# One decoder layer on one core: a recurrence's decay moved from two VectorE operations per step into the step's matrix, and a job count moved to later experts

## The chip, the cores and the metric

The kernel runs on one core of one Trainium2 chip. The metric is the device time of one launch in microseconds, the median of several runs. The profile is one execution under the hardware profiler, and "span" is the time from its first to its last instruction.

## The reference, cut to what matters

One layer of a decoder trunk for 512 prompt tokens and 8 sample tokens: an input projection, a convolution branch (group A), an RWKV-7 recurrence (group B, 8 heads of 64), an output projection, and a mixture of 64 experts.

```
def wkv_scan(s0, r, w, k, v, a, b):
    # S_t = S_{t-1} diag(w_t) + (S_{t-1} a_t) b_t^T + v_t k_t^T ;  y_t = S_t r_t
    def step(s, inp):
        r_t, w_t, k_t, v_t, a_t, b_t = inp
        sa = jnp.einsum("bhvk,bhk->bhv", s, a_t)
        s = s * w_t[:, :, None, :] + sa[..., None] * b_t[:, :, None, :] + v_t[..., None] * k_t[:, :, None, :]
        return s, jnp.einsum("bhvk,bhk->bhv", s, r_t)
...
y, new_wkv = wkv_scan(wkv_state.astype(jnp.float32), rh, heads(decay), kh, vh, -kk, kk * ah)
...
h = jnp.einsum("btc,cd->btd", jnp.concatenate([c.astype(x.dtype), o_rw], axis=-1), lp["w_out"])
x = layer_norm(ALPHA * x + h, lp["ln1_g"], lp["ln1_b"])
f = moe(...)            # sigmoid router, 8 of 64 experts per token, each a SwiGLU of width 256
x = layer_norm(ALPHA * x + f, lp["ln2_g"], lp["ln2_b"])
```

## The kernel before

All order is written out by hand, one program per engine, joined by semaphores; every engine works strictly through its own list. There are three blocks in time: `prepare` (projection of the columns, decays, keys, the small triangular systems), `recur_and_mix` (the recurrence, output projection, first layer norm, router, shared expert), and `experts`, whose five programs are called at the end of the block of `recur_and_mix`.

**The recurrence.** The 512 tokens are cut into NCH = 16 chunks of L = 32; TM = 4 blocks `j` hold CM = 4 chunks each, and groups `g` hold two chunks. The state lies as 128 partitions (two heads of 64 keys) by 4 x 64 values, in a ring of 8 copies, `state`. One step n turns copy n into copy n + 1:

- TensorE's `moves_of(g)` makes, for the two chunks of a group, a 64 x 64 matrix per head (`p_move[..., 0, ...]`, L1446) and the keys-by-values part (`p_move[..., 1, ...]`, L1451 and L1456). ScalarE copies both to `moves` in SBUF (`copy_moves`, L1734, semaphore `move_taken`).
- TensorE's `step(n)` (L1467) multiplies each head's matrix with the old state into PSUM `pst`, and signals `step_done`.
- VectorE's loop over n does `new = old * decay` (L2036, `m.chunk_decay`), `new = new + moves[..., 1]` (L2038), then other work that was spread over the steps by hand, and last `new = new + pst` (L2071), which signals `state_ready`. `step(n + 1)` waits for it.

The other work of VectorE in these steps is mainly the taps of the causal convolution (`Taps.take`, L165 and L167, three per step up to step 9 and 19 ahead of step 0), the state of the sample tokens, and pieces of the group norm (`centre`, `squares`, `invert`, `finish_out`). TensorE has, between the steps, `push` (L1395, L1402), `solve_push` (L1411), `moves_of`, `reads` (L1429), `outputs` (L1480, L1486, L1489), two late columns of the projection (`late_column`, L1594), `gates` (L1511, L1512) and small transposes. GpSimd clears used semaphores at the block's start and makes two constants; it has no other work in the recurrence.

**The experts.** For each expert q the order on TensorE is gate and up of expert q + 1 (`gate_up`, L2370), then down of expert q (`down`, L2398). The input of an expert is gathered by GpSimd and transposed by VectorE (`turn_pieces`, L2355, signals `x_ready`), two experts ahead. VectorE's loop over q: `place_pieces`/`place_weights` for expert q + 4, `turn_pieces` for q + 2, `gate_mul` for q + 1, `weigh_dve` for q, a membership test for q + 8 (`build_in_group`, L910), and, while q < 4, one of four parts of `count_jobs`, which counts how many overflow jobs there are (a token list longer than CAP = 96); the result is read only after the last expert. Weights go through six slots: the load of gate and up for expert q is issued when `gate_up` of expert q - 6 is over.

## Time and profile before

| | |
|---|---|
| median of 3 runs | 1088.68 us (1083.4, 1088.68, 1090.51) |
| profiled execution, its own time | 1090.93 us |
| its span | 1089.2 us |
| TensorE matmul busy | 1027.5 us, 94% of the span |
| VectorE busy | 704.0 us, 65% |
| GpSimd busy | 320.0 us, 29% |
| mean granted TensorE clock | 0.967 of full speed |

The profiled execution took 1.7 us more than its span. The recurrence stands at about 222 to 335 us, the experts at about 464 to 1049 us. "Granted clock" is the share of full TensorE speed that was granted; 1.0 is 2.4 GHz and 0.5 is 1.2 GHz. A float32 matmul of the source shows as two records (x16 stands for 8 matmuls).

### The profile page before, as it was taken

How to read it: one execution, taken by the hardware profiler on the slowest of the kernel's cores; microseconds unless marked ns; L12 is line 12 of the kernel's file. 1: busy time of each engine (PE TensorE's matmuls, PEld its weight loads, DVE VectorE, ACT ScalarE, POOL GpSimd, SP SyncE). 2: the span in 40 equal slices, each digit the busy share in tenths (PEclk: the TensorE clock that was granted, in tenths of full speed). 3: DMA queues.
4: the chain of work that ended last, by engine and by line, in shares of the span. 5: the costliest groups of instructions: out<-in, count | busy, mean ns of one | idle time of the engine just before them, and what ended most of it. 6: DMA issues, size and time to landing. Idle time of an engine off the chain costs nothing.

```text
span 1089.2 us, 32852 instructions
## 1 busy us (share of the span) xinstructions
PE 1027.5 (94%) x14462; PEld 743.0 (68%) x14463; DVE 704.0 (65%) x1541; ACT 225.3 (21%) x468; POOL 320.0 (29%) x328
## 2 busy tenths in 40 slices
PE   7999999888879999999999999999999999999985
PEld 6877887676654457677777777777777777777742
DVE  0789969689766686988655565556555655555315
ACT  2145512122446312010111111111111111111113
POOL 2000010000000001346444444454445454544310
PEclk9999999789868999999999999999999999999997
DMA  7221232250047438589999999999999999999954
GB/s 226 78 59 39 58 66 76 42 161 7 17 159 268 130 130 322 225 337 336 389 385 387 378 383 391 385 387 387 386 386 392 392 390 386 387 383 382 366 173 164
DMA packets 92156, 283.04 MB, mean 260 GB/s; under 512 B 22591, under 2 KB 49728, under 8 KB 67173
## 3 DMA queue, kind: packets, MB, share of 16 engines
q1 hardware_dynamic: 74685, 243.55, 57.8%
q0 software_dynamic: 16384, 34.14, 12.4%
q10 hardware_dynamic: 944, 3.24, 0.8%
q8 instruction: 114, 1.87, 0.7%
q14 instruction: 29, 0.24, 0.1%
HBM read 260.93 MB, written 36.65 MB: 273 GB/s over the span
## 4 chain that ended last, share of the span: by engine, by line
PE 66%; DVE 9%; issue 2%; ACT 2%; DMA 1%; SPq 0%; POOLq 0%; DVEq 0%
PE ph L2370 32%; PE ph L2398 21%; PE ph L1553 3%; PE ph L1571 2%; DVE w_exp L167 2%; PE ph L1696 1%; PE pst L1467 1%; DMA scr_f<-arena,row 1%; PE pz_late L1511 1%; PE pz_late L1512 1%; PE pt L1486 0%; PE pz_late L1594 0%; DVE w_exp L2347 0%; PE pst L1546 0%; PE pt L921 0%
## 5 line engine op out<-in xcount | busy, mean ns | idle before, releaser
L2370 PEld LDWEIGHTS ph<-arena,w_exp 128*64 128x64 f32 x8192 | 341.6, 139 | 52.9 <-issue 48.3
L2370 PE MATMUL ph<-arena,w_exp 128*64 128x96 f32 x8192 | 353.5, 247 | 3.7 <-DVE arena L2355 3.7
L965 POOL DMA_INDIRECT x_area<-scr_x,piece_row x192 | 195.9, 1020 | 245.6 <-PE ph L2370 105.2
L2398 PE MATMUL ph<-w_exp,arena 128*96 128x512 f32 x512 | 235.1, 602 | 1.2 <-DVE arena L2388 1.2
L511 PE MATMUL pz<-w_exp 128*128 128x260 f32 x672 | 156.7, 391 | 0.3 <-ACT w_exp L326 0.3
L2398 PEld LDWEIGHTS ph<-w_exp,arena 128*96 128x96 f32 x512 | 78.2, 162 | 110.4 <-issue 102.2
L511 PEld LDWEIGHTS pz<-w_exp 128*128 128x128 f32 x672 | 128.3, 194 | 22.7 <-issue 2.7
L2416 DVE TENSOR_SCALAR arena<-ph,row_weight 96x512 f32<-96x512 f32 x64 | 47.8, 747 | 140.6 <-PE ph L2398 140.6
L2425 POOL DMA_INDIRECT scr_f<-arena,row x64 | 98.8, 1544 | 67.6 <-issue 41.2
L2379 ACT ACTIVATE arena<-ph 128x192 f32<-128x192 f32 x64 | 21.1, 330 | 414.8 <-PE ph L2370 407.8
L2355 DVE STREAM_TRANSPOSE arena<-x_area 128x768 f32<-128x768 f32 x64 | 104.2, 1628 | 0.5 <-DMA x_area<-scr_x,piece_row 0.5
L167 DVE SCALAR_TENSOR_TENSOR w_exp<-arena,w_exp 128x512 f32<-128x512 f32 x120 | 90.0, 750 | 3.8
L2386 DVE TENSOR_TENSOR arena<-arena,ph 128x192 f32<-128x192 f32 x64 | 22.5, 351 | 95.6 <-ACT arena L2379 95.6
L2408 ACT ACTIVATE arena<-ph,row_weight 96x512 f32<-96x512 f32 x64 | 43.7, 682 | 107.5 <-PE ph L2398 107.5
L1571 PE MATMUL ph<-w_exp 128*128 128x512 f32 x128 | 56.9, 596 | 0.0
L1571 PEld LDWEIGHTS ph<-w_exp 128*128 128x128 f32 x128 | 23.7, 190 | 28.8 <-issue 28.4
L943 DVE TENSOR_SCALAR piece_row<-found 32x3 uint32<-32x3 f32 x240 | 39.2, 163 | 4.4
L952 DVE COPY row_weight<-found 32x2 f32<-32x2 f32 x180 | 37.8, 210 | 3.1
L797 POOL COPY w_exp<-w_exp 128x8 f32<-128x8 f32 x4 | 2.6, 654 | 125.2 <-DVE w_exp L715 125.2
L910 DVE TENSOR_TENSOR arena<-slot_index,position 128x480 bf16<-128x480 f32 x60 | 38.4, 644 | 0.0
L1364 POOL MEMSET arena<- 128x64 f32 x1 | 0.2, 151 | 112.7 <-PE ph L1583 112.7
L1356 POOL MEMSET arena<- 128x128 f32 x1 | 0.2, 204 | 110.0 <-PE ph L1411 110.0
(385 smaller groups left out, 1039.6 us busy)
## 6 DMA issues: line engine op xcount, KB each, us to landing
w_exp<-in_exp_up_dram SPq DMA_DIRECT2D x64, 1024.0 KB, 26.8
w_exp<-in_exp_down_dram SPq DMA_DIRECT2D x64, 1024.0 KB, 28.6
w_exp<-in_exp_gate_dram SPq DMA_DIRECT2D x64, 1024.0 KB, 23.3
w_exp<-in_w_in_dram SPq DMA_DIRECT2D x22, 512.0 KB, 3.7
w_exp<-in_x_prompt_dram SPq DMA_DIRECT2D x8, 512.0 KB, 5.2
w_exp<-in_w_out_dram SPq DMA_DIRECT2D x2, 2048.0 KB, 11.4
w_exp<-scr_f SPq DMA_DIRECT2D x8, 512.0 KB, 5.4
x_area<-scr_x,piece_row POOLq DMA_INDIRECT x192, 6.5
```

Source lines behind the costliest of these rows:

```text
L167: self.ch.link(self.nc.vector.scalar_tensor_tensor(out, u, w, out, ALU.mult, ALU.add))
L511: last = nc.tensor.matmul(banks(pz[0:w, c % 2, :])[:, b, :], m.w_col[:, c % WB, k, 0:w], halves(m.x_t[:, k, :])[:, b, :], start=(k == 0), ...
L910: nc.vector.tensor_tensor(m.members[:, e], m.slot_index[:].unsqueeze(1).broadcast_to([P, NT, CAP]), src.unsqueeze(2).broadcast_to([P, NT, ...
L943: last = nc.vector.tensor_scalar(m.piece_row[32 * quad:32 * (quad + 1), s, :], m.found[rows, :, 0], float(QUADS), float(QUADS * TT + quad) ...
L965: nc.gpsimd.indirect_dma_start(m.x_pieces[:, s, r, :], None, m.scr_x1.rearrange("t (q c) -> (t q) c", q=QUADS), bass.IndirectOffsetOnAxis( ...
L1571: last = nc.tensor.matmul(ph[0:n, i % 2, c * 512:(c + 1) * 512], lhs, w_out[c][:, kw, :], start=(part == 0 and k == 0), stop=(part == 1 an ...
L2355: nc.vector.transpose(x_list_t[:, s % 2].rearrange("p k (r t) -> p r k t", r=RUNS), m.x_pieces[:, s].rearrange("p r (c k) -> p r k c", k=K ...
L2370: last = nc.tensor.matmul(pgu[64 * half:64 * half + 64, s % 2, (2 * part + j) * CAP:(2 * part + j + 1) * CAP], w[job.slot][:, k, f0:P * ha ...
L2398: last = nc.tensor.matmul(pyl[0:CAP, c, :], hid[:, s % 2, j, :], m.expert_down[job.slot][:, j, c * 512:(c + 1) * 512], start=(j == 0), sto ...
L2408: nc.scalar.activation(y_list[:, s % 2, 0:512], pyl[0:CAP, 0, :], ACT.Copy, scale=row_weight[0:CAP, job.l, 1:2]).then_inc(y_act, 1)
L2416: nc.vector.tensor_scalar(y_list[:, s % 2, 512:1024], pyl[0:CAP, 1, :], row_weight[0:CAP, job.l, 1:2], None, ALU.mult).then_inc(y_dve, 1)
L2425: nc.gpsimd.indirect_dma_start(m.scr_f[s % 2], bass.IndirectOffsetOnAxis(ap=row[:, job.l:job.l + 1], axis=0), y_list[:, s % 2, :], None, b ...
```

## The change

1. The decay goes into the matrix. GpSimd writes, for each chunk n, a diagonal matrix per head from an identity `eye` and `chunk_decay` (`place_decay`, 128 x 256, DIAGS = 3 buffers laid over `m.table_rows`; buffer n % 3 is free when the group that used it is made). In `moves_of` TensorE adds it: four 64 x 64 matmuls of `ident` with `decay_diag` per `i`, ahead of those of L1446, which now accumulate (`start=False`). `moves_of` waits for `decay_placed`.
2. VectorE does one operation per step, `new = moves[..., 1] + pst`. The waits for `y_done` and `move_taken` move to it.
3. `count_jobs` runs at q = 9 to 12 instead of q = 0 to 3.
4. The semaphore `ln_loaded` is dropped; its two loads count on `loaded`.

```
+                def place_decay(n):
+                    if n >= DIAGS:
+                        pool.wait_ge(move_done, (n - DIAGS) // 2 + 1)
+                    nc.gpsimd.tensor_tensor(decay_diag[:, n % DIAGS, :].rearrange("p (i c) -> p i c", i=CT),
+                                            eye.unsqueeze(1).broadcast_to([P, CT, N]),
+                                            m.chunk_decay[:, :, n:n + 1].broadcast_to([P, CT, N]), ALU.mult).then_inc(decay_placed, 1)
+                for n in range(DIAGS):
+                    place_decay(n)
                 for spent in m.spent:
                     pool.sem_clear(spent)
                 pool.sem_inc(spent_cleared)
-                ch = Chain(pool, m.pool_step, m.pool_count)
+                for n in range(DIAGS, NCH):
+                    place_decay(n)
                 pool.wait_ge(w2_done, TM)
...
+                    pe.wait_ge(decay_placed, 2 * g + 2)
                     for i in range(CT):
+                        for h in (2 * i, 2 * i + 1):
+                            for c in range(2):
+                                nc.tensor.matmul(p_move[rows(h), c, 0, i, :], m.ident[rows(h), rows(h)],
+                                                 decay_diag[rows(h), (2 * g + c) % DIAGS, i * N:(i + 1) * N], start=True, stop=False)
...
-                                nc.tensor.matmul(p_move[rows(h), c, 0, i, :], w1[q, hc], m.b_rows[q, j, hc], start=True, stop=True)
+                                nc.tensor.matmul(p_move[rows(h), c, 0, i, :], w1[q, hc], m.b_rows[q, j, hc], start=False, stop=True)
...
                 for n in range(NCH):
                     j, c = n // CM, n % CM
-                    old, new = state[:, n % RING], state[:, (n + 1) % RING]
-                    dve.wait_ge(state_ready, n + 1)
-                    if n + 1 >= RING:
-                        dve.wait_ge(y_done, (n + 1 - RING) // CM + 1)
-                    ch.link(tt(new, old, m.chunk_decay[:, :, n:n + 1].broadcast_to([P, CT, N]), ALU.mult))
-                    dve.wait_ge(move_taken, n // 2 + 1)
-                    ch.link(tt(new, new, moves[:, (n // 2) % SETS, n % 2, 1].rearrange("p (i n) -> p i n", i=CT), ALU.add))
+                    new = state[:, (n + 1) % RING]
...
+                    if n + 1 >= RING:
+                        dve.wait_ge(y_done, (n + 1 - RING) // CM + 1)
+                    dve.wait_ge(move_taken, n // 2 + 1)
                     dve.wait_ge(step_done, n + 1)
-                    tt(new, new, pst[:], ALU.add).then_inc(state_ready, 1)
+                    tt(new, moves[:, (n // 2) % SETS, n % 2, 1].rearrange("p (i n) -> p i n", i=CT), pst[:], ALU.add).then_inc(state_ready, 1)
...
+    COUNT_AT = 9
...
-            if q < 4:
-                count_jobs(q)
+            if COUNT_AT <= q < COUNT_AT + 4:
+                count_jobs(q - COUNT_AT)
```

On TensorE, before: the start of `moves_of(1)`, the group of chunks 2 and 3, up to its wait and its first rows (names are output<-moving, stationary).

```order
L1446 MATMUL ph<-w_exp,arena 64x64 [waits move_taken]
L1446 MATMUL ph<-w_exp,arena 64x64 x3
L1451 MATMUL ph<-w_exp 64x64 x4
L1456 MATMUL ph<-w_exp 64x64 x4
L1446 MATMUL ph<-w_exp,arena 64x64 x4
```

On TensorE, now, the same place.

```order
L1462 MATMUL ph<-table,ident 64x64 [waits decay_placed,move_taken]
L1462 MATMUL ph<-table,ident 64x64 x3
L1468 MATMUL ph<-w_exp,arena 64x64 x4
L1473 MATMUL ph<-w_exp 64x64 x4
L1478 MATMUL ph<-w_exp 64x64 x4
L1462 MATMUL ph<-table,ident 64x64 x4
```

Four matmuls (L1462) stand ahead of every twelve, 16 per group and 128 in all, and the group's first one waits for GpSimd too.

On VectorE, before: step 1 of the recurrence.

```order
L2036 TENSOR_TENSOR x_area<-x_area 128x256 [waits state_ready]
L2038 TENSOR_TENSOR x_area<-x_area,w_exp 128x256 [waits move_taken,vector_step]
L167 SCALAR_TENSOR_TENSOR w_exp<-arena,w_exp 128x512 [waits vector_step] x3
L1996 TENSOR_TENSOR arena<-w_exp,arena 128x1024 [waits vector_step]
L1997 TENSOR_REDUCE arena<-arena 128x16 [waits vector_step]
L2071 TENSOR_TENSOR x_area<-x_area,pst 128x256 [waits step_done,vector_step]
```

On VectorE, now, the same step.

```order
L167 SCALAR_TENSOR_TENSOR w_exp<-arena,w_exp 128x512
L167 SCALAR_TENSOR_TENSOR w_exp<-arena,w_exp 128x512 [waits vector_step] x2
L2018 TENSOR_TENSOR arena<-w_exp,arena 128x1024 [waits vector_step]
L2019 TENSOR_REDUCE arena<-arena 128x16 [waits vector_step]
L2090 TENSOR_TENSOR x_area<-w_exp,pst 128x256 [waits step_done,move_taken,vector_step]
```

The two operations at the step's start are gone; the last one now adds `moves` to `pst`.

On VectorE, now, between the membership test of q = 9 and the transposition for expert 12: the end of the first part of the count, which stood between experts 0 and 3 before.

```order
L2570 SCALAR_TENSOR_TENSOR cnt<-ones,cnt 128x64 [waits vector_step]
L2572 TENSOR_TENSOR arena<-cnt,job_index 128x2752 [waits vector_step]
L943 TENSOR_SCALAR piece_row<-found 32x3 [waits added0,vector_step]
L943 TENSOR_SCALAR piece_row<-found 32x3 x3
L952 COPY row_weight<-found 32x2 x3
L954 TENSOR_SCALAR row<-row_weight 96x1 [waits vector_step]
L2375 STREAM_TRANSPOSE arena<-x_area 128x3x8x32 [waits bonus_in,gathered0]
```

What moved is the block of the count; the operations around it are the same in number and order.

## Rows read from the trace of the kernel before

**Rows 1.** The page: the chain that ended last, and TensorE in it.

```profile
PE 66%; DVE 9%; issue 2%; ACT 2%; DMA 1%; SPq 0%; POOLq 0%; DVEq 0%
```

**Rows 2.** Timeline of VectorE in the recurrence: start, duration, line, names, [idle before, releaser].

```profile
244.25 0.42 DVE L2036 TENSOR_TENSOR x_area<-x_area 128x256 f32<-128x256 f32 x1
244.71 0.42 DVE L2038 TENSOR_TENSOR x_area<-x_area,w_exp 128x256 f32<-128x256 f32 x1
245.16 2.33 DVE L167 SCALAR_TENSOR_TENSOR w_exp<-arena,w_exp 128x512 f32<-128x512 f32 x3
...
268.98 0.41 DVE L2071 TENSOR_TENSOR x_area<-x_area,pst 128x256 f32<-128x256 f32 x1
...
327.06 0.40 DVE L2071 TENSOR_TENSOR x_area<-x_area,pst 128x256 f32<-128x256 f32 x1
```

**Rows 3.** Who waited for whom, 222 to 340 us: total, times, longest.

```profile
DVE x_area L2071 <- PE pst L1467: 13.4, 4, 5.8
PE pst L1467 <- issue: 5.2, 2, 3.9
PE pst L1467 <- DVE x_area L2071: 4.2, 3, 1.7
```

**Rows 4.** Timeline of TensorE: a step; later the start of a group, a step, outputs.

```profile
257.86 0.68 PE L1467 MATMUL pst<-x_area,w_exp 64*64 64x64 f32 x16 [1.51 <-DVE x_area L2071]
...
263.78 0.34 PE L1446 MATMUL ph<-w_exp,arena 32*64 32x64 f32 x8
...
265.34 0.68 PE L1467 MATMUL pst<-x_area,w_exp 64*64 64x64 f32 x16
265.95 0.34 PE L1480 MATMUL pt<-x_area,w_exp 64*32 64x64 f32 x16
266.22 0.31 PE L1486 MATMUL pt<-w_exp 32*32 32x64 f32 x8
```

**Rows 5.** Timeline of TensorE at the lower clock: a step and what follows.

```profile
285.48 1.12 PE L1467 MATMUL pst<-x_area,w_exp 64*64 64x64 f32 x16
286.53 0.46 PE L1480 MATMUL pt<-x_area,w_exp 64*32 64x64 f32 x16
```

**Rows 6.** Stretches: window, length, busy of each engine (instructions), granted clock, DMA.

```profile
222.00:269.00 47.00, 40.72 (x1196) 31.20 (x1196) 44.48 (x68) 11.74 (x22) 0.00 (x0) 0.89 0.31 96
269.00:328.00 59.00, 46.09 (x1526) 34.77 (x1527) 43.50 (x84) 24.06 (x59) 0.83 (x4) 0.79 0.26 86
284.00:288.00 4.00, 3.79 (x111) 3.22 (x117) 3.83 (x7) 1.01 (x1) 0.00 (x0) 0.50 0.01 4
```

**Rows 7.** Timeline: GpSimd operations and VectorE operations beside them, 430 to 449 us.

```profile
430.19 1.28 POOL L1366 TENSOR_TENSOR arena<-arena 128x520 f32<-128x520 f32 x1 [19.03 <-ACT arena L1896]
430.47 1.08 DVE L2136 TENSOR_TENSOR arena<-arena 128x40 f32<-128x40 f32 x1
...
448.56 0.74 POOL L1374 TENSOR_TENSOR arena<-arena 128x260 f32<-128x260 f32 x1 [2.27 <-ACT arena L1903]
```

**Rows 8.** Timeline of VectorE in the experts: the count's first operation, what follows it, the transposition.

```profile
482.60 0.22 DVE L2546 MEMSET cnt<- 128x192 f32 x1
...
488.68 0.87 DVE L943 TENSOR_SCALAR piece_row<-found 32x3 uint32<-32x3 f32 x4
...
490.27 1.56 DVE L2355 STREAM_TRANSPOSE arena<-x_area 128x768 f32<-128x768 f32 x1
```

**Rows 9.** The chain that ended last, 491 to 508 us: start, duration, what.

```profile
491.88 6.77 PE ph L2370 x128
498.65 3.60 PE ph L2398 x8
502.26 5.44 PE ph L2370 x128
```

**Rows 10.** Who waited in the experts, 455 to 560 us.

```profile
PE ph L2370 <- DVE arena L2355: 3.7, 1, 3.7
```

**Rows 11.** Loads of gate weights, 900 to 1000 us; last column: issue to landing.

```profile
w_exp<-in_exp_gate_dram SPq DMA_DIRECT2D x11, 1024.0 KB, 35.5
```

More of the change, by code:

```diff
@@ L1062, in recur_and_mix @@
         p_sum = ph[:, 1, :]
+        DIAGS = 3
+        decay_diag = m.table_rows[:, 0:2 * DIAGS * CT * N].bitcast(F32).rearrange("p (s n) -> p s n", s=DIAGS)
+        eye = m.position[:].rearrange("p e i -> p (e i)")[:, 0:N]
         w_out = m.w_out_half
@@ L1132, in recur_and_mix @@
         move_taken = sem("move_taken")
+        decay_placed = sem("decay_placed")
         step_done = sem("step_done")
@@ L1159, in recur_and_mix @@
         x_loaded = m.x_again_loaded
-        ln_loaded = sem("ln1_loaded")
         sh_loaded = sem("sh_loaded")
@@ L1282, in _ @@
                 sp.wait_ge(state_ready, NCH + 1)
-                sp.dma_start(ln_g[:], m.vec["ln1_g"].broadcast_to([P, D])).then_inc(ln_loaded, 16)
-                sp.dma_start(ln_b[:], m.vec["ln1_b"].broadcast_to([P, D])).then_inc(ln_loaded, 16)
+                sp.dma_start(ln_g[:], m.vec["ln1_g"].broadcast_to([P, D])).then_inc(loaded, 16)
+                sp.dma_start(ln_b[:], m.vec["ln1_b"].broadcast_to([P, D])).then_inc(loaded, 16)
                 sp.dma_start(sh_w[1], m.sh_up.rearrange("(k p) n -> p k n", p=P)).then_inc(sh_loaded, 16)
@@ L1350, in _ @@
             def _(pool):
+                ch = Chain(pool, m.pool_step, m.pool_count)
+                ch.link(nc.gpsimd.tensor_tensor(eye, m.ident[:, 0:N], m.ident[:, N:2 * N], ALU.add))
+                def place_decay(n):
[6 more added lines that the diff above has]
+                    place_decay(n)
                 for spent in m.spent:
@@ L1654, in _ @@
                 turn(1)
-                pe.wait_ge(loaded, 16 * 2)
+                pe.wait_ge(loaded, 16 * 4)
                 logits(0)
@@ L2120, in _ @@
                 nc.vector.tensor_copy(before_b[:], before[:])
-                dve.wait_ge(ln_loaded, 32)
+                dve.wait_ge(loaded, 16 * 4)
                 dve.wait_ge(o_ready, NT)
@@ L2127, in _ @@
                 dve.wait_ge(scores_ready, 1)
-                dve.wait_ge(loaded, 16 * 2)
+                dve.wait_ge(loaded, 16 * 4)
                 ch.link(nc.vector.tensor_tensor(sel[:], scores[:], router_b[:].unsqueeze(1).broadcast_to([P, NT, E]), ALU.add))
```

## The prediction

> **What bounds the kernel now.** I read the chain that ended last first: two thirds of it are TensorE, 9% VectorE [rows 1]. So the question for a change that takes work from VectorE is where those 9% lie. A good part lies in the recurrence. In its first half, from 222 us to the end of the closing add of step 4 at 269.4 us, VectorE runs nearly without a break: 19 taps, then step after step, each a scale, an add, other work and the closing add [rows 2]. It is busy for 44.5 of 47 us there [rows 6]. In the second half the closing add waits for TensorE four times, 13.4 us in all, while TensorE waited for the closing add three times, 4.2 us in all: 1.51 us at 256 us, the other 2.7 us at steps 13 and 14, at 320 to 325 us [rows 3, 4]. TensorE's further idle time is "issue" in the middle of blocks, the longest 3.9 us inside a step [rows 3]. TensorE's clock is not full either: its mean is 0.89 in the first half and 0.79 in the second, with stretches at 0.50, which is 1.2 GHz, such as 284 to 288 us [rows 6]; they follow pauses of TensorE. So the second half is TensorE's. After the recurrence nothing depends on it but through its end: what it gains or loses is carried to the end of the kernel, as long as the experts' weights follow (below).
>
> The experts are TensorE's, 9.04 us each (5.44 + 3.60), with one wait for VectorE early on [rows 9, 10].
>
> **Part 1, VectorE's two operations.** From one start to the next L2036 and L2038 take 0.46 us each (244.25, 244.71, 245.16) [rows 2]. Thirty-two of them are 14.6 us of VectorE's time: 4.6 us in steps 0 to 4, where VectorE is last, 10.1 us in steps 5 to 15, where mostly TensorE is last and the gain is only a longer wait. Exceptions are steps 13 and 14, whose 2 x 0.91 = 1.8 us of 2.7 us of TensorE's waits come back.
>
> **Part 2, GpSimd's sixteen writes.** The nearest row is a GpSimd tensor operation of 128 x 260, 0.74 us; these are 128 x 256 [rows 7]. TensorE hardly waits for them: the first three come at 222 us and are needed at 232.6 us, and of each later group one is left to write after the group before, beside reads or a step. But they cost VectorE. While GpSimd's 128 x 520 operation ran from 430.19 to 431.47 us, VectorE's 128 x 40 operation with two inputs in SBUF, which began at 430.47, lasted 1.08 us, to 431.55; by its size it would be some 0.2 us [rows 7]. It stood still until GpSimd was through. Nearly all of VectorE's work in the first half has two inputs in SBUF (taps, products for the sample state). Writes of chunks 0 to 10 fall before 269 us, eleven; I take ten as blocking (one meets a reduction or the closing add): 10 x 0.74 = +7.4 us. So the first half becomes 7.4 - 4.6 = **+2.8 us**, not a gain. Without any blocking it would be about -1 us: TensorE's two groups ahead of step 0 grow (part 3), so that step 0 would not gain and only the steps after it would. The five writes of the second half fall mostly where VectorE waits anyway.
>
> The Trainium skill, "SBUF — State Buffer", section "SBUF: two separate sides", says that the port pair which VectorE and GpSimd share is an exclusive lock held for a whole instruction, also against a VectorE operation with two SBUF inputs when GpSimd reads SBUF. By that rule, the trace agrees: 1.08 us beside 1.28 us. It speaks against this change.
>
> **Part 3, TensorE's 128 matmuls.** None with this shape and order is in the trace. The nearest is a step: 8 matmuls of 64 x 64 from 265.34 to 265.95 us, 76 ns each at full clock, and from 285.48 to 286.53 us, 131 ns each, at half [rows 4, 5]. Cheap bound: the 64*32 form of L1480, 8 in 0.27 us, 34 ns [rows 4]. Dear bound: in a step, heads alternate between the two halves of the array, here two in a row use the same quarter; if this forbids all overlap, twice the step's price, 152 ns. I take the step's price, being the same shape: 16 x 76 = 1.2 us per group, 2.1 us at half clock. In the first half four groups add 4.9 us to TensorE, which has 1.5 us of waits there and VectorE's later end to hide in; VectorE stays last at most steps, and I add nothing. In the second half four groups, two of them at half clock: 2 x 1.2 + 2 x 2.1 = 6.6 us on the path, less the 1.8 us of part 1: **+4.8 us**.
>
> Recurrence: 2.8 + 4.8 = **+7.6 us**. Bounds: with 34 ns 2 x 0.66 + 2 x 1.3 = 3.9 us less in the second half; with 152 ns about 6.6 us more in the second half and 4 us more in the first (TensorE last there too). Instruction supply: TensorE's "issue" gaps were some 14 us in this block for about 5,450 records of both kinds; 512 more would give 1.3 us by proportion, or none, since these are slow instructions. In the range only.
>
> **Part 4, the count.** Its first part takes from 482.60 to 488.68 us, 6.1 us, and pushes the transposition to 490.27. TensorE waits 3.67 us, and the gate-and-up that follows takes 6.77 us instead of 5.44 behind that pause [rows 8 to 10]. Both go: -5.0 us. The same 6.1 us at q = 9 meets a VectorE that has idle time, but enough? From the end of the weighing on: weighing 0.66, test 0.57, count 6.08, indices and weights 1.59 (488.68 to 490.27), transposition 1.57: 10.5 us, against 9.04 us until TensorE needs it. So TensorE waits 1.5 us there, with up to 1.3 us of slower matmuls behind it: +1.5 to +2.8 us. The three other parts, 3 us each, leave 7.4 us and fit. Net **-3.0 us** (bounds -3.5 and -2.2).
>
> Can the experts keep a gain? Loads of weights take 35.5 us to land late in the experts, while a slot is filled some 48 us (five periods and a down) before use [rows 11]. There are 12 us of room, so both gains and losses ahead of the experts reach the end.
>
> Dropping `ln_loaded` costs nothing: the loads it merges with are issued earlier on the same queue.
>
> **The sum.** 7.6 - 3.0 = +4.6 us on the profiled execution: 1090.9 + 4.6 = 1095.5 us. That execution stands 2.2 us over the median, so against the median of the runs: 1088.7 + 4.6 = **1093 us**.
>
> **Rivals.**
> (a) The clock holds (faster side). With the new matmuls TensorE has fewer and shorter pauses in the second half. What half clock costs now is half of the time spent at it: 284 to 290 us (2.8), 305.7 to 316.5 us (5.4), 324.7 to 333 us (4): 12 us, of which VectorE's own chain would leave some 8. If it went, the recurrence would be 7.6 - 8 - 1.8 (the new matmuls' own half clock) = -2 us, the whole -5 us: 1084 us; without blocking 1080. Against it: the long "issue" pauses come in the middle of blocks and stay, and blocking makes VectorE later, so pauses too. Its point of decision is whether 284 to 290 us shows 1.0. Chance 0.15.
> (b) The new matmuls do not overlap (slower side): 152 ns each, 2.4 to 4.2 us per group. Second half 13.2 instead of 6.6 us, first half +4 us: +15 us in the recurrence, 1088.7 + 15.2 = about 1101 to 1104 us. For it: order of heads; against: even these use only a quarter of the array each, and other rows show neighbours overlapping. It decides from about 120 ns per matmul. Chance 0.17.
> (c) No blocking: GpSimd's writes slip in between. First half -1 instead of +2.8: 1089 us. Against it is the one row above. Chance 0.18.
> (d) The count gives back all it took, through lower clock and a queue of late transpositions over q = 9 to 12: 1096 us. Chance 0.1.
>
> **How the numbers follow.** My forecast has 0.4. All cases but (b) end between 1080 and 1097 us; (b) reaches 1104. I leave out the ends of (a) and (b), 2 in 10: 1082 to 1101 us. One per cent, about what this kernel's measurement can tell from no change, is 10.9 us: 1077.8 to 1099.6. Faster by more: only (a) with (c) and cheap matmuls, 0.05. Slower by more: (b) and part of the stall by instruction supply, 0.17. Within: 0.78.
>
> **What would show it.** GpSimd: 16 operations of about 0.75 us or more in 222 to 300 us; taps beside them at 1.5 instead of 0.76 us. The closing add of step 4 at about 272 us. L1462 in fours at 0.3 us; groups 2.6 to 2.8 us at full clock instead of 1.56. The closing add of step 15 some 7 us later than 327. In the experts no wait at q = 1, one of about 1.5 us for the transposition of expert 12. I would be wrong if the taps keep their 0.76 us, if the clock stays at 1.0 from 280 us on, or if L1462 takes over 120 ns per matmul.

## The result, and the profile after

| | before | after |
|---|---|---|
| median of 42 runs each, us | 1089.68 | 1092.27 |
| lowest to highest, us | 1082.94 to 1095.74 | 1087.01 to 1101.83 |
| profiled execution, us | 1090.9 | 1094.03 |
| its span, us | 1089.2 | 1092.3 |
| VectorE busy, us | 704.0 | 690.0 |
| last closing add of the recurrence, counted from the block's first VectorE operation, us | 104.7 | 114.5 |

The ratio of after to before is 1.0028, with a 95% interval of 1.0015 to 1.0042: 3.1 us slower (1.6 to 4.6). VectorE lost 14 us of work and the kernel became slower.

The block of the recurrence begins at 222.34 us in the trace of before and at 223.74 us in that of after, behind code that is the same; over all the traces of this study that start varies from 221.0 to 225.6 us. So times in the recurrence are compared below from that start on.

The page of after, the chain that ended last, by engine (before: [rows 1]):

```profile
PE 70%; DVE 5%; ACT 2%; issue 1%; DMA 1%; POOL 0%; SPq 0%; POOLq 0%; DVEq 0%
```

VectorE's 9% of the chain became 5%, TensorE's 66% became 70%.

Timeline of VectorE after (start, duration, line, names, [idle before, releaser]), which answers to [rows 2]: the first taps, the closing adds of steps 0, 4 and 15.

```profile
223.74 0.27 DVE L2048 MEMSET x_area<- 128x256 f32 x1 [0.41 <-PEq L279]
...
224.15 1.06 DVE L167 SCALAR_TENSOR_TENSOR w_exp<-arena,w_exp 128x512 f32<-128x512 f32 x1
...
249.08 0.42 DVE L2090 TENSOR_TENSOR x_area<-w_exp,pst 128x256 f32<-128x256 f32 x1 [3.71 <-ACT w_exp L1756]
...
273.13 0.42 DVE L2090 TENSOR_TENSOR x_area<-w_exp,pst 128x256 f32<-128x256 f32 x1 [2.96 <-PE pst L1489]
...
338.27 0.40 DVE L2090 TENSOR_TENSOR x_area<-w_exp,pst 128x256 f32<-128x256 f32 x1
```

The closing add of step 0 already waits, 3.71 us, for ScalarE's copy of the group's matrices (L1756), and that copy waits for TensorE's group. It comes 3.9 us later than before (25.3 us from the block's start against 21.4). In steps 1 to 3, where VectorE is last, each step is 1.04 us shorter, so that the closing add of step 3 is only 0.8 us late. That of step 4 waits again, 2.96 us, for TensorE, and comes 2.8 us later than before (49.4 us against 46.6); that of step 15 comes 9.8 us later.

Who waited for whom after, 222 to 345 us (total, times, longest), which answers to [rows 3]:

```profile
DVE x_area L2090 <- PE pst L1489: 15.5, 4, 5.9
DVE x_area L2090 <- ACT w_exp L1756: 15.0, 3, 8.6
...
PE pst L1489 <- DVE x_area L2090: 1.4, 2, 0.7
```

VectorE's waits ahead of the closing add grew from 13.4 to 30.5 us: 17 us, more than the whole 14.6 us of the two operations taken out. TensorE's waits for the closing add fell from 4.2 to 1.4 us.

Timeline of TensorE after at full clock, answering to [rows 4]: the start of a group (first of its four blocks), the second block, and the step behind the group.

```profile
268.77 0.46 PE L1462 MATMUL ph<-table,ident 64*64 64x64 f32 x8
269.15 0.34 PE L1468 MATMUL ph<-w_exp,arena 32*64 32x64 f32 x8
269.32 0.29 PE L1473 MATMUL ph<-w_exp 32*64 32x64 f32 x8
269.43 0.29 PE L1478 MATMUL ph<-w_exp 32*64 32x64 f32 x8
269.66 0.45 PE L1462 MATMUL ph<-table,ident 64*64 64x64 f32 x8
...
272.33 0.68 PE L1489 MATMUL pst<-x_area,w_exp 64*64 64x64 f32 x16
```

A group takes 272.33 - 268.77 = 3.56 us where it took 1.56 us. A block takes 0.89 us: 0.38 for the four new matmuls, 0.17 from L1468 to L1473 (0.11 or 0.12 inside a run of such matmuls) and 0.23 from L1478 to the next L1462. A similar group at half clock (320.57 to 326.47 us) takes 5.90 us, against 2.76 before.

The stretches of [rows 6] after (length, busy time of PE, PEld, DVE, ACT, POOL with instructions, granted clock, DMA):

```profile
222.00:269.00 47.00, 43.35 (x1115) 33.95 (x1103) 41.28 (x56) 10.76 (x22) 8.30 (x10) 0.85 0.31 95
269.00:328.00 59.00, 52.97 (x1696) 41.83 (x1693) 24.78 (x46) 19.08 (x43) 4.98 (x11) 0.80 0.25 81
```

And the 8 us that follow the last closing add, before and then after:

```profile
327.06:335.06 8.00, 8.00 (x196) 4.56 (x196) 5.52 (x9) 3.63 (x14) 0.00 (x0) 0.56 0.36 129
```

```profile
338.27:346.27 8.00, 8.00 (x206) 4.79 (x205) 6.85 (x10) 6.31 (x21) 0.00 (x0) 1.00 0.66 195
```

TensorE works without a pause in both, at a granted clock of 0.56 before and 1.00 after. From the last closing add to the first gate-and-up of the experts it took 137.4 us before and 134.4 us after.

In the experts, who waited for the transposition of moved rows, 555 to 600 us (the later place of the count), and VectorE there:

```profile
PE ph L2390 <- DVE arena L2375: 1.3, 1, 1.3
```

```profile
573.78 3.02 DVE L2572 TENSOR_TENSOR arena<-cnt,job_index 128x2752 f32<-128x2752 f32 x1
...
578.16 1.56 DVE L2375 STREAM_TRANSPOSE arena<-x_area 128x768 f32<-128x768 f32 x1
```

At q = 1 there is no wait any more. The gate-and-up that follows the 1.3 us took 5.50 us: no slow matmuls behind it. From the first gate-and-up to the end of the last down the experts took 589.7 us before and 586.1 us after.

So the profiled pair adds up: block's start +1.4, recurrence +9.8, from there to the experts -3.0, experts -3.6, what follows them -1.5 (the first scatter to memory in the chain behind the last down took 7.87 instead of 8.86 us): +3.1 us, the difference of the spans.

### The profile page after: what moved, and what is told of

Read it like the earlier page. It is cut to its first block, busy times and chain, and to the rows that moved or that the text cites. A ratio compares the mean times of both kernels' runs of the same rounds, so it can differ in the third digit from the quotient of the medians.

```text
span 1092.3 us, 33335 instructions
## 1 busy us (share of the span) xinstructions
PE 1043.2 (96%) x14718; PEld 757.9 (69%) x14719; DVE 690.0 (63%) x1509; ACT 225.2 (21%) x468; POOL 331.1 (30%) x345
## 3 DMA queue, kind: packets, MB, share of 16 engines
q0 software_dynamic: 16384, 34.14, 12.3%
## 4 chain that ended last, share of the span: by engine, by line
PE 70%; DVE 5%; ACT 2%; issue 1%; DMA 1%; POOL 0%; SPq 0%; POOLq 0%; DVEq 0%
PE ph L2390 31%; PE ph L2418 21%; PE ph L1575 3%; PE ph L1593 2%; PE ph L1462 1%; PE pz_late L1616 1%; PE ph L1718 1%; PE pst L1489 1%; PE ph L1468 1%; DMA scr_f<-arena,row 1%; PE pt L1508 1%; DVE w_exp L2367 1%; PE ph L1473 0%; PE pt L1502 0%; PE pz_late L1533 0%
## 5 line engine op out<-in xcount | busy, mean ns | idle before, releaser
L511 PE MATMUL pz<-w_exp 128*128 128x260 f32 x672 | 159.3, 395 | 0.3 <-ACT w_exp L326 0.3
L511 PEld LDWEIGHTS pz<-w_exp 128*128 128x128 f32 x672 | 130.0, 196 | 23.8 <-issue 3.1
L1361 POOL TENSOR_TENSOR table<-position,x_area 128x256 f32<-128x256 f32 x16 | 12.2, 782 | 78.2 <-PE ph L1478 78.1
```

The lines of the kernel that those rows point to most:

```text
L511: last = nc.tensor.matmul(banks(pz[0:w, c % 2, :])[:, b, :], m.w_col[:, c % WB, k, 0:w], halves(m.x_t[:, k, :])[:, b, :], start=(k == 0), ...
```

## The experiments

Each ratio is to runs of the kernel before on the same chip. For TensorE's groups one number is read from each trace: a group at full clock, from its first matmul to the first of the step behind it. I list them together, since they are what the theories differ in.

| run | ratio, 95% interval | group at full clock, us | last closing add from the block's start, us | to the experts, us | experts, us |
|---|---|---|---|---|---|
| before | | 1.56 | 104.7 | 137.4 | 589.7 |
| after | 1.0028 (1.0015 to 1.0042) | 3.56 | 114.5 | 134.4 | 586.1 |
| e1 count only | 0.9942 (0.9920 to 0.9964) | as before | 105.7 | 139.5 | 586.1 |
| e2 alternate | 1.0023 (0.9998 to 1.0047) | 3.54 | 115.3 | 134.4 | 587.2 |
| e3 full height | 1.0067 (1.0042 to 1.0093) | 4.38 | 121.2 | 134.4 | 588.0 |
| e4 writes only | 1.0013 (0.9990 to 1.0037) | as before | 104.6 | 133.4 | 589.7 |
| e5 batch of 16 | 0.9998 (0.9977 to 1.0018) | 2.63 | 108.8 | 134.4 | 586.7 |
| e6 batch of 4 | 0.9972 (0.9949 to 0.9995) | 2.57 | 100.9 | 140.9 | 586.4 |
| e7 quarters | 1.0083 (1.0054 to 1.0111) | 3.45 | 114.7 | 134.4 | 586.1 |
| e8 GpSimd both | 0.9915 (0.9885 to 0.9946) | as before | 101.2 | 133.9 | 586.1 |
| e9 decay only | 1.0095 (1.0066 to 1.0125) | as after | 110.6 | 134.4 | 591.2 |
| e10 matmuls only | 1.0113 (1.0077 to 1.0150) | 3.57 | 109.0 | 136.3 | 591.2 |
| e11 GpSimd both, early count | 0.9936 (0.9910 to 0.9962) | as before | 100.1 | 138.3 | 590.0 |
| e12 GpSimd both, count split | 0.9913 (0.9880 to 0.9946) | as before | 99.1 | 133.9 | 585.3 |

The last three columns are each of one profiled execution. The recurrence of the changed kernel is in two of them unchanged (after and e9) and ended at 114.5 and 110.6 us: so its end is known to some 4 us, and a difference there counts only where it is larger or where the ratio says the same. A profiled execution can also stand well off the median of its runs: that of e4 took 1086.28 us where the median is 1093.18, that of e10 1095.28 us against 1100.42.

**e1, the count alone** (`COUNT_AT = 9`).

```
-            if q < 4:
-                count_jobs(q)
+            if COUNT_AT <= q < COUNT_AT + 4:
+                count_jobs(q - COUNT_AT)
```

> The kernel before with the count at q = 9 to 12 and nothing else of the change. Theory from the two traces (the count gave -5.0 us at q = 1 and took back 1.4 us at q = 9): -3.6 us, ratio 0.9967. My prediction had -3.0 us, 0.9972. Rival (d), the count takes back all: 1.000. The recurrence must stand as before (a group 1.56 us, end of the last closing add 327.5 us within the offset of the run), and the wait at q = 9 about 1.3 us.

Measured: 0.9942, that is -6.3 us (-8.7 to -3.9), more than expected. The experts took 3.6 us less, from 589.7 to 586.1 us. That is what the waits explain: 3.7 us and the slower gate-and-up behind it (1.3 us) gone at q = 1, a wait of 1.3 us new at q = 9. The rest of the ratio isn't in the experts; its interval ends within 0.3 us of -3.6 us. Rival (d) falls: the count keeps what it gained.

**e2, alternating heads.**

```
-                        for h in (2 * i, 2 * i + 1):
-                            for c in range(2):
+                        for c in range(2):
+                            for h in (2 * i, 2 * i + 1):
```

> The changed kernel with the new matmuls in another order: the chunk outside, the head inside, so that two in a row use different halves of the array. Theory A, the quarter forbids overlap: two in a row of the same head take 128 ns each, alternating heads take the step's 76 ns; a group 2.8 us instead of 3.6 at full clock, 4.9 instead of 6.0 at half; recurrence 4 to 6 us shorter than in the changed kernel, ratio to the kernel before 0.997 to 0.999. Theory B, 128 ns is the price of these matmuls by their size or their weight load whatever the order: groups stay at 3.6 us, ratio 1.003 as the changed kernel.

Measured: the first block of a group, timeline of TensorE at full clock:

```profile
266.87 0.45 PE L1462 MATMUL ph<-table,ident 64*64 64x64 f32 x8
267.25 0.34 PE L1468 MATMUL ph<-w_exp,arena 32*64 32x64 f32 x8
267.42 0.29 PE L1473 MATMUL ph<-w_exp 32*64 32x64 f32 x8
267.53 0.29 PE L1478 MATMUL ph<-w_exp 32*64 32x64 f32 x8
267.76 0.45 PE L1462 MATMUL ph<-table,ident 64*64 64x64 f32 x8
```

The block takes 0.89 us, as in the changed kernel. The order of the heads, on which my rival (b) and my first theory behind the result rested, makes no difference.

**e3, the full height.** The four new matmuls of a block become two of 128 rows.

```
-                        for h in (2 * i, 2 * i + 1):
-                            for c in range(2):
-                                nc.tensor.matmul(p_move[rows(h), c, 0, i, :], m.ident[rows(h), rows(h)],
-                                                 decay_diag[rows(h), ...], start=True, stop=False)
+                        for c in range(2):
+                            nc.tensor.matmul(p_move[:, c, 0, i, :], m.ident[:], decay_diag[:, ...], start=True, stop=False)
```

> The changed kernel with one matmul over 128 rows (the whole identity) in place of the two of an even and an odd head: 8 instead of 16 per group. Theory A (no overlap within a quarter, so each of the 16 costs its own stream of about 128 ns at full clock): 8 x 0.11 to 0.13 = about 1.0 us per group instead of 2.05, a group 2.6 us; 5 to 7 us less than the changed kernel, ratio to the kernel before 0.996 to 0.998. Theory B (the price goes by the array's area or the weight load grows with the rows): 8 x 0.25 = 2.0 us, groups stay at 3.6 us, ratio 1.003.

Measured: worse than either theory. Timeline of TensorE, one block:

```profile
271.52 0.66 PE L1461 MATMUL ph<-table,ident 128*128 128x64 f32 x4
272.11 0.34 PE L1466 MATMUL ph<-w_exp,arena 32*64 32x64 f32 x8
...
272.61 0.66 PE L1461 MATMUL ph<-table,ident 128*128 128x64 f32 x4
```

Two matmuls take 0.59 us where four took 0.38, a block 1.09 instead of 0.89 us. So one of 128 x 128 by 64 columns costs 0.30 us with its share of the border, over three times one of 64 x 64 (67 ns with its share, below), and half as many are no saving.

**e5, all 16 ahead of the group.** What was left was the border between the forms: the new matmuls have 64 rows, their neighbours 32, and each block goes from one to the other and back. Here a bank's part is one accumulation, begun by the first new matmul and ended by the last product, so that the sixteen can stand together.

```
+                    for i in range(CT):
+                        for c in range(2):
+                            for h in (2 * i, 2 * i + 1):
+                                nc.tensor.matmul(p_move[rows(h), c, 0, i, :], m.ident[rows(h), rows(h)],
+                                                 decay_diag[...], start=i == 0, stop=False)
                     for i in range(CT):
...
```

The other 48 matmuls have start=False, and stop=True only in the last block. The order of heads is that of e2, which made no difference.

> The changed kernel with all 16 new matmuls of a group (64 x 64 each, as before) ahead of the group's other 48, instead of four ahead of each of four blocks; each bank's part is one accumulation. Theory C, from the traces so far: a new matmul costs the step's 76 ns, and each change between matmuls of 64 rows and of 32 rows costs about 0.1 us, eight times per group (16 x 0.076 + 8 x 0.1 = 2.0 us, measured 2.05 us at full clock). Then two changes are left: 1.2 + 0.2 = 1.4 us per group, a group 3.0 us at full clock instead of 3.6, 4 to 6 us less in the recurrence than the changed kernel, ratio to the kernel before 0.998. Theory B (128 ns by size or weight load, wherever they stand): a group stays at 3.6 us, ratio 1.003.

Measured, timeline of TensorE:

```profile
266.54 1.15 PE L1462 MATMUL ph<-table,ident 64*64 64x64 f32 x32
267.61 0.34 PE L1469 MATMUL ph<-w_exp,arena 32*64 32x64 f32 x8
...
269.17 0.51 PE L1490 MATMUL pst<-x_area,w_exp 64*64 64x64 f32 x10
```

Sixteen matmuls in 267.61 - 266.54 = 1.07 us: 67 ns each, the change into the 32-row form included, and about 58 ns without it. The group takes 2.63 us, 1.07 more than before. Its other 48 matmuls take 2.63 - 1.07 = 1.56 us, as before, so that their new start and stop flags cost nothing. It holds two changes of form, one into 32 rows and one out of it. The changed kernel has six changes more, and is 3.56 - 2.63 = 0.93 us longer: **0.155 us per change of form** (I expected 0.1).

One other reading of the same gap is that L1468 adds to what L1462 has just written. Against it, L1478 adds to what L1473 has just written, also four matmuls later, and a run of them takes the usual 0.11 or 0.12 us; but no run separates the two fully.

In the ratios, 1.0028 became 0.9998; the two intervals overlap a little, but the group's price is not noise: the record of the sixteen matmuls is 1.15 us long in each of the five groups of e5 where they ran at full clock without a break. Theory B (128 ns per matmul) falls.

The price could have been read in the trace of before. There too a run of four matmuls takes longer when another form follows: 0.11 us from L1486 to L1489, both 32 x 32, but 0.22 us from L1489 to the 64 x 32 of L1480.

```profile
266.47 0.29 PE L1486 MATMUL pt<-w_exp 32*32 32x64 f32 x8
266.58 0.29 PE L1489 MATMUL pt<-w_exp 32*32 32x64 f32 x8
266.80 0.34 PE L1480 MATMUL pt<-x_area,w_exp 64*32 64x64 f32 x16
```

**e6, four matmuls of 256 columns** in place of those sixteen.

```
+                    for c in range(2):
+                        for h in range(2):
+                            nc.tensor.matmul(pm[rows(h), c, 0:CT * N], m.ident[rows(h), rows(h)], decay_diag[rows(h), ..., :], start=True, stop=False)
```

> As the batch of 16, but four matmuls of 64 x 64 by 256 columns instead of sixteen of 64 columns. Theory C: the columns cost the same 1.2 us or, with fewer weight loads, less, and two changes of form 0.2 us: a group 2.6 to 3.0 us, ratio 0.996 to 0.998. Theory B by weight loads (16 x 128 ns is load time): 4 loads in place of 16, 0.5 us, a group 2.1 us, ratio 0.995. If the price is by columns streamed alone at 128 ns per 64: no change, 3.6 us.

Measured, timeline of TensorE:

```profile
263.72 1.08 PE L1461 MATMUL ph<-table,ident 64*64 64x256 f32 x8
264.73 0.34 PE L1468 MATMUL ph<-w_exp,arena 32*64 32x64 f32 x8
```

1.01 us for the same columns: here the price goes by columns, and twelve weight loads fewer save 0.06 us. The last closing add came at 100.9 us, 3.8 us ahead of before (104.7); 3.5 us of that were lost again behind it, where TensorE ran at half clock for the first 8 us (140.9 us to the experts, 137.4 before and 134.4 in the changed kernel). The ratio, 0.9972, is that of the count alone within the intervals: done in this way the decay's part costs about what it relieves, to within some 3 us.

**e7, quarters.** Each new matmul becomes two of 32 x 32.

```
+                        for c in range(2):
+                            for s in range(2):
+                                for h in (2 * i, 2 * i + 1):
+                                    r = slice(N * (h % 2) + L * s, N * (h % 2) + L * (s + 1))
+                                    nc.tensor.matmul(p_move[r, c, 0, i, :], m.ident[r, r], decay_diag[r, ...], start=True, stop=False)
```

> The changed kernel with each 64 x 64 identity matmul split in two of 32 x 32 by 64 columns (the diagonal's zero blocks are left out, results the same), in the old place, four blocks of eight. Theory C with the change of form as the cost: still eight changes (32 x 32 is another form than 32 x 64), 8 x 0.1 + 32 x 0.03 (the price of the 32-row matmuls) = 1.8 us, a group 3.3 us. Theory C', only 64-row matmuls are hindered by 32-row ones: 32 x 0.03 = 1.0 us, a group 2.5 us. Theory B (128 ns each matmul): 4 us, a group 5.6 us.

Measured, timeline of TensorE, one block:

```profile
270.88 0.42 PE L1464 MATMUL ph<-table,ident 32*32 32x64 f32 x16
271.24 0.34 PE L1470 MATMUL ph<-w_exp,arena 32*64 32x64 f32 x8
...
271.74 0.43 PE L1464 MATMUL ph<-table,ident 32*32 32x64 f32 x16
```

A block takes 0.86 us with its eight matmuls in 0.36: hardly better, and a group 3.45 us. If a matmul of 32 x 32 costs the 28 ns that L1486 shows in the trace of before (four in 0.11 us), eight are 0.22 us. The block's twelve old matmuls take 0.35 us (three runs of 0.11 or 0.12), so that 0.86 - 0.35 - 0.22 = 0.29 us are left for the two borders, where 2 x 0.155 would be 0.31. So the border costs about as much between 32 x 32 and 32 x 64, and it isn't the step from 32 rows to 64 alone. Why the ratio, 1.0083, is above that of the changed kernel isn't shown by the trace, whose recurrence and experts are as long as there; it stays open.

**e4, GpSimd's writes alone.** TensorE doesn't use them; all else is as before.

```
+                for n in range(NCH):
+                    if n >= DIAGS:
+                        pool.wait_ge(move_done, (n - DIAGS) // 2 + 1)
+                    ch.link(nc.gpsimd.tensor_tensor(decay_diag[:, n % DIAGS, :]..., eye..., m.chunk_decay[:, :, n:n + 1]..., ALU.mult))
```

> The kernel before with GpSimd's sixteen writes of the diagonals added, by which nothing is computed: VectorE keeps its two operations, TensorE its matmuls, the count stays. (The merged semaphore of the vectors' loads comes along.) As predicted, blocking: VectorE's work of the first half +7.4 us, the closing add of step 4 at 269 + 7 us, ratio about 1.006. Theory from the trace of the changed kernel, in which GpSimd does the waiting: VectorE within +1.5 us in the first half, ratio 1.000 to 1.0015, GpSimd's operations 0.62 us alone and up to 1 us each beside VectorE.

Measured: 1.0013 (0.9990 to 1.0037). GpSimd, and VectorE's first 19 taps, both from the timeline:

```profile
224.21 2.67 POOL L1360 TENSOR_TENSOR table<-position,x_area 128x256 f32<-128x256 f32 x3
...
305.24 0.62 POOL L1360 TENSOR_TENSOR table<-position,x_area 128x256 f32<-128x256 f32 x1 [14.14 <-PE ph L1472]
```

```profile
224.31 16.19 DVE L167 SCALAR_TENSOR_TENSOR w_exp<-arena,w_exp 128x512 f32<-128x512 f32 x19
...
272.45 0.41 DVE L2087 TENSOR_TENSOR x_area<-x_area,pst 128x256 f32<-128x256 f32 x1
```

A write takes 0.62 us alone and 0.9 us beside the taps. The 19 taps took 14.82 us before and 16.19 us with five writes beside them: 0.27 us per write, not 0.74. The closing add of step 4 came 1.9 us later (272.45 - 223.90 = 48.5 against 46.6 us) with eleven writes behind it, 0.17 us each on the mean. They are not equal: five cost 1.37 us beside the taps, the next four nothing (step 0 from the end of the taps took 6.18 us and step 2 7.26, before 6.18 and 7.25), and two 0.53 us in step 4. Two of those that cost VectorE nothing took 2.02 us themselves, beside the product for the sample state: there GpSimd did the waiting.

```profile
244.59 2.02 POOL L1360 TENSOR_TENSOR table<-position,x_area 128x256 f32<-128x256 f32 x2 [5.43 <-PE ph L1472]
```

VectorE is held up, but for a fraction of my price. In this trace the last closing add came no later at all (104.6 us); as the execution was the fastest of its twelve, the ratio is the better measure of the whole, and it leaves room for 4 us.

**e8, GpSimd does the scale and the addition**, VectorE only the closing add, TensorE nothing new; with the count late. This is the way to take work from VectorE that the other runs pointed to. It changes two things, and e11 separates them.

```
+                for n in ON_POOL:
+                    pool.wait_ge(state_ready, n + 1)
...
+                    ch.link(nc.gpsimd.tensor_tensor(new, old, m.chunk_decay[...], ALU.mult))
+                    pool.wait_ge(move_taken, n // 2 + 1)
+                    nc.gpsimd.tensor_tensor(new, new, moves[...], ALU.add).then_inc(decayed, 1)
```

> The kernel before with VectorE's two operations (scale of the state, addition of moves) done by GpSimd in all sixteen steps, nothing for TensorE, and the count at q = 9. By my prediction's rule of blocking (GpSimd 0.74 us each stops VectorE): 32 x 0.6 to 0.74 against 32 x 0.46 saved, first half +2 to +3 us, ratio about 1.000 with the count's -3.6 us. By what the writes alone showed (+1.9 us at step 4 for eleven writes, nothing at the end): 10 operations until step 4 cost 1.7 us and save 4.6 us, -3 us there, further on GpSimd's pair (1.3 us) is hidden but for the last three steps, where it follows the closing add and lengthens each by about 0.4 us: recurrence -1 to -3 us, with the count 0.994 to 0.996.

Measured: 0.9915 (0.9885 to 0.9946), 9.3 us faster than before; I had expected 0.994 to 0.996, into which the interval just reaches. GpSimd in one step of the first half, and in one where VectorE waits:

```profile
251.19 1.06 POOL L1361 TENSOR_TENSOR x_area<-x_area 128x256 f32<-128x256 f32 x1 [3.59 <-DVE x_area L2083]
252.33 1.19 POOL L1363 TENSOR_TENSOR x_area<-x_area,w_exp 128x256 f32<-128x256 f32 x1
...
274.47 0.62 POOL L1361 TENSOR_TENSOR x_area<-x_area 128x256 f32<-128x256 f32 x1 [3.20 <-DVE x_area L2083]
275.17 0.72 POOL L1363 TENSOR_TENSOR x_area<-x_area,w_exp 128x256 f32<-128x256 f32 x1
```

VectorE in the same step:

```profile
250.69 0.42 DVE L2083 TENSOR_TENSOR x_area<-x_area,pst 128x256 f32<-128x256 f32 x1
...
251.70 0.58 DVE L1989 TENSOR_TENSOR w_exp<-w_exp 128x8 f32<-128x8 f32 x1
252.20 2.66 DVE L167 SCALAR_TENSOR_TENSOR w_exp<-arena,w_exp 128x512 f32<-128x512 f32 x3
...
257.67 0.42 DVE L2083 TENSOR_TENSOR x_area<-x_area,pst 128x256 f32<-128x256 f32 x1
```

GpSimd's operations mostly take 1.06 us beside VectorE, and 0.62 and 0.72 us where it waits. The small operation L1989 took 0.16 us before and takes 0.58; it ends at 252.28 us, 0.03 us behind GpSimd's first operation (251.19 + 1.06). The three taps took 2.32 and now take 2.66: VectorE pays 0.76 us for the two, 0.38 each. The step takes 257.67 - 250.69 = 6.98 us against 7.25 before, 0.27 less; this is the dearest of these steps, the others to step 4 gain 0.33 to 0.47 us. Together that gives 46.6 - 44.7 = 1.9 us at step 4. The rest of the recurrence's gain lies at its end: the last two intervals between closing adds are 2.0 and 2.4 us, where they were 3.0 and 2.9, so that the last closing add comes 3.5 us earlier; and TensorE's clock is full behind it:

```profile
324.96:332.96 8.00, 8.00 (x205) 4.95 (x206) 7.32 (x10) 5.72 (x20) 0.47 (x2) 1.00 0.71 223
```

133.9 us to the experts in place of 137.4, and 3.6 us in the experts.

**e9, the decay alone** (the changed kernel with `COUNT_AT = 0`).

> The changed kernel with the count back at q = 0 to 3. Theory: the two halves of the change add up. The changed kernel stands at 1.0028 and the count at about -3.6 us (0.9967), so the decay alone makes 1.006, with 1.005 to 1.009 where the other run of the count alone (0.9942) is nearer; the last closing add 114.5 us after the block's start as in the changed kernel (104.7 before), and a wait of 3.7 us at q = 1. Rival: the count's gain came from its meeting with the later recurrence; then 1.003 and no such wait.

Measured: 1.0095 (1.0066 to 1.0125), +10.4 us, and a wait of 3.9 us for the transposition at q = 1. 1.0095 x 0.9942 = 1.0036, inside the changed kernel's interval: the two parts add up. The last closing add, 110.6 us, missed the expected 114.5, with the same code in the recurrence; up to step 4 the two traces agree (48.9 and 49.4 us), the rest arises behind it.

**e10, TensorE's part alone.** The 128 matmuls run on a matrix of zeros and add nothing; VectorE keeps its two operations.

```
+                        for h in (2 * i, 2 * i + 1):
+                            for c in range(2):
+                                nc.tensor.matmul(p_move[rows(h), c, 0, i, :], m.ident[rows(h), rows(h)],
+                                                 zeros[rows(h), i * N:(i + 1) * N], start=True, stop=False)
```

> The kernel before with TensorE's part alone: the 128 new matmuls in their four blocks per group, but on a matrix of zeros written once, so that they add nothing; VectorE keeps its two operations, GpSimd writes nothing else, the count stays. Theory C: a group 3.6 us at full clock instead of 1.56, 6.0 at half, and the path goes through it: last closing add 104.7 + 11 to 13 us (9.8 in the changed kernel, in which VectorE's two operations are gone; they were worth only 1 to 3 us of their 14.6), ratio 1.008 to 1.012. My prediction's sizes: +8.6 us (76 and 131 ns, no relief), ratio 1.008. If VectorE's two operations were worth their full 14.6 us on the path, the last closing add would come over 20 us later, 1.02.

Measured: 1.0113 (1.0077 to 1.0150), +12.3 us. So the matmuls alone cost what the whole decay's part costs. Against e9's +10.4 us the relief of VectorE, less GpSimd's disturbance, is worth some 2 us, which the intervals don't tell from nothing; it is certainly not 14.6 us. The last closing add came 4.3 us later than before, not the expected 11 to 13: the profiled execution was the fastest of its six, and the clock that TensorE was granted in it, from 222 to 269 and from 269 to 328 us, was 0.93 and 0.88, where after had 0.85 and 0.80. Its row in the table understates the run, and only the ratio is used here.

**e11 and e12, GpSimd with the count early, and with the count in five parts.** In e12 the first part ends behind the comparisons; the sum over experts and the largest operation become a part of their own, one expert later (q = 9 to 13).

```
+            elif part == 1:
                 ch.link(nc.vector.tensor_tensor_scan(cnt[:, 2, :], m.ones[:, 0:E], cnt[:, 1, :], 0.0, ALU.mult, ALU.add))
```

> GpSimd does the scale and the addition in all sixteen steps as in the run before, but with the count left at q = 0 to 3. The recurrence as there (last closing add 101 us after the block's start, 3.5 us ahead of before), and 3.6 us more in the experts: 0.995 to 0.996 if the parts add up (0.9915 with the count late).

> GpSimd does the scale and the addition, and the count is done at q = 9 to 13 in five parts: its first part of 6.1 us is split after the comparisons (3.0 us) and the rest of it (3.3 us, with the largest operation) comes one expert later. Theory: the wait of 1.3 us for the transposition of expert 12 goes, -1.3 us against the version with four parts, 0.990 (0.9915 there); if the weighing and the transposition are late for another reason, the wait stays and the ratio too.

Measured: 0.9936 (0.9910 to 0.9962) and 0.9913 (0.9880 to 0.9946). The first is what GpSimd's help brings by itself: 7.0 us (4.1 to 9.8). The early count costs the experts 4.0 us again (590.0 against 586.1). Split, no wait is left; VectorE at expert 12:

```profile
564.21 3.02 DVE L2566 TENSOR_TENSOR arena<-cnt,job_index 128x2752 f32<-128x2752 f32 x1
...
568.83 1.57 DVE L2368 STREAM_TRANSPOSE arena<-x_area 128x768 f32<-128x768 f32 x1
```

The transposition ends at 570.40 us and TensorE's gate-and-up begins at 571.66 us, in turn. The experts took 585.3 us, 0.8 less than with four parts; the ratio can't show that, and e8 and e12 stand as equals. Both beat the kernel before and the changed one by 9 and 12 us.

## Why the prediction was right, and where it was not

I predicted 1093 us for 1088.7, +4.6 us; the medians differ by 2.6 us and the ratio says 3.1 (1.6 to 4.6). Direction, size and the class "within 1%" hold, and so does the reason in the main: TensorE's added matmuls cost more than VectorE's relief is worth. That the size came so near is partly luck. Blocking was 5.5 us too dear, TensorE's groups were too cheap in both halves, and 3.0 us came back behind the recurrence by a clock that I had not foreseen; these cancel.

- **That the recurrence's second half is TensorE's, and VectorE's relief there only a longer wait**: right. The waits ahead of the closing add went from 13.4 to 30.5 us [rows 3]. Of these, 6.7 us are new in the first half (steps 0 and 4), and the second half went from 13.4 to 23.8 us, by 10.4 where I had counted 10.1 us of relief.
- **Part 1, VectorE's relief** (4.6 us in the first half): the operations went, and where VectorE stayed last the relief was a little more than counted, 1.04 us per step instead of 0.92. But VectorE did not stay last. The groups ahead of step 0 delayed it by 3.9 us; 3.1 us were regained in steps 1 to 3, and 2.0 us lost again at step 4, which waited for TensorE.
- **Part 2, blocking, +7.4 us**: over-sized. The term "10 x 0.74" measured 1.9 us (e4); the changed kernel's own taps took 15.95 us against 14.82, and the first of them 1.06 us, not 1.5. The row from which I took it ([rows 7]) showed one VectorE operation that stood still behind one of GpSimd, longer than these; I charged each write in full. What the runs measured is from nothing to 0.42 us of VectorE's time for a GpSimd operation of 0.62 us, and about as much of GpSimd's: either engine does the waiting. The Trainium skill, "SBUF — State Buffer", section "SBUF: two separate sides", says that the shared port pair is held exclusively for a whole instruction by whichever starts first. That agrees with L1989 in e8, which ended 0.03 us behind GpSimd's operation, and the rule by itself doesn't say that VectorE is the one to wait.
- **The first half, +2.8 us**: measured +2.8 us at the closing add of step 4, and this is luck: blocking was 5.5 us too dear, and the groups' delay, which I had hidden behind VectorE, was left out.
- **Part 3, 76 ns per matmul, 1.2 us per group at full clock and 2.1 at half**: the matmul's price was near (67 ns in e5), the group's was not: +2.0 and +3.1 us. What failed is the sentence that takes the step's price "being the same shape": in the step a run of equal matmuls stands behind one border, here each four stand between two. The missing term is six changes of form more per group, 0.155 us each. The Trainium skill, "TensorEngine Tiling (Array Packing)", section "Tiling Modes", states that changing the tiling mode drains TensorE; the runs agree that a change costs and give it this price, but don't show the drain itself. I didn't weigh it, and it spoke against this change. With it the second half would have been 2 x 2.0 + 2 x 3.1 - 1.8 = +8.4 us instead of +4.8. Measured was 9.8 - 2.8 = +7.0 in the trace of after, but +3.6 in that of e9, whose recurrence is the same: the price of a group is sure, what it adds to the second half only within these two.
- **Rival (b)** came nearer to the measured group at full clock (2.4 us against 2.0; at half clock 3.1 lies between my 2.1 and its 4.2) for a reason that e2 and e5 refute, and with it 1101 us. With the changes of form in it a new matmul cost 2.0 / 16 = 125 ns, beyond the 120 at which the rival was to decide, and still the kernel didn't end there: what it lost was partly given back behind the recurrence.
- **That what the recurrence loses is carried to the end**: only in part. Of 9.8 us 3.0 came back in the outputs and gates behind the last closing add, which ran at full clock instead of 0.56. Over all the traces this stretch took 133.4 to 134.4 us where its first 8 us ran at 1.00, and 136.3 to 140.9 us where they ran at 0.50 to 0.65. What sets it at the end of the recurrence I didn't separate.
- **Rival (a)**, that the clock holds: its point of decision, 1.0 at 284 to 290 us, was met, and its gain did not come.

```profile
284.00:290.00 6.00, 5.80 (x218) 4.91 (x214) 4.75 (x8) 2.24 (x4) 1.18 (x2) 1.00 0.04 9
```

The stretches at half clock went elsewhere: the granted clock was 0.58 from 294 to 302 us and 0.50 from 312 to 331, and over the second half it was 0.80 after and 0.79 before. One stretch of 6 us was too short a sign.
- **Part 4, the count, -3.0 us**: -3.6 in the traces. The wait at q = 9 was 1.3 us (expected 1.5), and the matmuls behind it were not slower, 5.50 us, so that the cheap end of +1.5 to +2.8 us held.
- **Rival (c)**, no blocking, is nearer to the truth than the blocking of my forecast (1.9 us against 7.4 and nothing); alone it would have given 1089 us, and TensorE's dearer groups moved the time back up.

## What to carry to other kernels

Work that leaves an engine is worth what its waits then show: here 14 us taken from VectorE came back as 17 us more of waiting, while its substitute stood on TensorE's path. Before inserting small matmuls among others, compare their forms: four of 64 x 64 between neighbours of 32 x 64 cost at least as much in the two borders (0.31 us) as in themselves (some 0.23), and putting all sixteen in one run nearly halves the bill (1.07 us instead of 2.0). The two operations given to GpSimd, which was idle, with no new matmul, brought 0.64% by themselves (e11), and 0.85% with the late count (e8).

## What the runs showed of the hardware that was not expected

- A change of form between neighbouring fp32 matmuls cost 0.155 us at full clock, both between 64 x 64 and 32 x 64 and about as much between 32 x 32 and 32 x 64 (e5, e7).
- The order of the array's halves in which matmuls of 64 x 64 follow each other made no difference: 3.54 and 3.56 us per group (e2). One of 128 x 128 by 64 columns took 0.22 to 0.30 us (0.59 for two, without and with 0.155 for the border), one of 64 x 64 by 64 columns 58 to 67 ns (1.07 for sixteen, likewise; e3, e5).
- Sixteen matmuls of 64 columns and four of 256 take 1.07 and 1.01 us (e5, e6).
- A GpSimd operation with two SBUF inputs of 128 x 256 takes 0.62 or 0.72 us alone, up to 1.2 us beside a busy VectorE, and costs VectorE from nothing to 0.42 us (e4, e8).
- The same 8 us of work behind the recurrence ran at a granted clock of 0.50, 0.56, 0.65 or 1.00 in kernels that hardly differ there, and the stretch to the experts was 2 to 7 us longer where it was not 1.00.
